# Stick-breaking values of the prompt: value columns stationary, two heads on two halves of the array

**Profile.** The page is one execution under the profiler, slowest core; times in us unless marked ns, Lnnn a source line. Parts: engine busy times, 40 slices in busy tenths (PEclk is TensorE's granted clock), DMA queues, the critical chain, the costliest instruction groups (busy, mean ns, idle before and its releaser), DMA issues. The chain is left out here.

```text
span 3202.4 us, 50812 instructions
## 1 busy us (share of the span) xinstructions
PE 2777.0 (87%) x21040; PEld 2119.2 (66%) x21040; DVE 1598.9 (50%) x2127; ACT 893.5 (28%) x1537; POOL 112.2 (4%) x260
## 2 busy tenths in 40 slices
PE   6989999999978788599788999998998788886995
PEld 5767677677755556478576767766776566555784
DVE  5624345444147677554365444444431656766543
ACT  3122222222234454311131222222221434443111
POOL 0000000000001111000000000000000101110000
PEclk9999999999988888799899999999999767987998
DMA  5467786677321111344344778775762211113434
GB/s 198 147 233 273 257 294 232 226 240 250 120 76 33 38 44 31 130 149 139 108 171 172 269 261 288 264 241 202 248 218 84 69 36 42 32 31 133 161 124 171
DMA packets 315349, 515.21 MB, mean 161 GB/s; under 512 B 40192, under 2 KB 110976, under 8 KB 315136
## 3 DMA queue, kind: packets, MB, share of 16 engines
q1 hardware_dynamic: 315136, 512.17, 47.4%
HBM read 431.86 MB, written 80.22 MB: 160 GB/s over the span
## 5 line engine op out<-in xcount | busy, mean ns | idle before, releaser
L335 PE MATMUL A_acc<-A_w_hi,A_ht_hi 128*128 128x512 f32 x1728 | 721.3, 417 | 41.4 <-DVE A_w_lo L543 19.8
L335 PE MATMUL A_acc<-A_w_lo,A_ht_hi 128*128 128x512 f32 x1728 | 684.4, 396 | 0.0
L335 PE MATMUL A_acc<-A_w_hi,A_ht_lo 128*128 128x512 f32 x1728 | 684.3, 396 | 0.0
L335 PEld LDWEIGHTS A_acc<-A_w_hi,A_ht_hi 128*128 128x128 f32 x1728 | 331.5, 192 | 138.4 <-issue 27.0
L335 PEld LDWEIGHTS A_acc<-A_w_hi,A_ht_lo 128*128 128x128 f32 x1728 | 330.3, 191 | 73.7
L335 PEld LDWEIGHTS A_acc<-A_w_lo,A_ht_hi 128*128 128x128 f32 x1728 | 331.9, 192 | 57.6
L558 DVE STREAM_TRANSPOSE A_kt<-A_kt 128x2048 f32<-128x2048 f32 x128 | 293.1, 2302 | 87.1 <-DMA A_kt<-in_cache_da_k 75.4
L829 PEld LDWEIGHTS B_ov<-B_nat_v,B_wt 128*128 128x128 f32 x1728 | 243.7, 224 | 88.0 <-issue 65.8
L808 PE MATMUL B_sc<-B_kt,B_qt 64*128 64x512 f32 (+3 forms) x768 | 255.9, 630 | 50.7 <-ACT B_ew L869 33.8
L829 PE MATMUL B_ov<-B_nat_v,B_wt 128*128 128x64 f32 (+1 forms) x1728 | 266.6, 315 | 13.6 <-ACT B_wt L853 7.9
L441 ACT ACTIVATE A_stage<-A_acc 128x512 f32<-128x512 f32 x180 | 107.1, 595 | 415.8 <-PE A_acc L335 280.8
(11 more groups left out here) (133 smaller groups left out, 3214.3 us busy)
## 6 DMA issues: line engine op xcount, KB each, us to landing
A_kt<-in_cache_da_k SPq DMA_DIRECT2D x64, 1024.0 KB, 11.1
A_v<-in_cache_da_v SPq DMA_DIRECT2D x64, 1024.0 KB, 6.0
A_kt<-in_cache_sb_k SPq DMA_DIRECT2D x64, 1024.0 KB, 11.4
A_v<-in_cache_sb_v SPq DMA_DIRECT2D x64, 1024.0 KB, 5.7
A_w_raw<-in_w_in SPq DMA_DIRECT2D x96, 512.0 KB, 4.6
tmp_gates<-A_stage SPq DMA_DIRECT2D x72, 256.0 KB, 4.6
D_gate<-tmp_gates SPq DMA_DIRECT2D x72, 256.0 KB, 3.6
D_w_raw<-in_w_merge SPq DMA_DIRECT2D x32, 512.0 KB, 5.9
```

Source lines behind the costliest of these rows:

```text
L335: last = nc.tensor.matmul(acc[:, n % 2, :], h[:, k, rows], w[:, slot, cols], start=(k == 0 and j == 0), stop=(k == KC - 1 and j == 2))
```

**Starting point.**

| what | value |
|---|---|
| time, median of 3 runs (range) | 3205.1 us (3204.2 to 3208.45) |
| span of the profiled execution | 3202.4 us |
| TensorE matmul busy | 2777.0 us (87%) |
| VectorE busy | 1598.9 us (50%) |
| ScalarE busy | 893.5 us (28%) |
| value products of the prompt (L829), matmul busy | 266.6 us, 1728 matmuls |
| transposes of the prompt (L787), matmul busy | 152.8 us, 864 matmuls |

**Task.**

```python
def sb_attn_block(q, k, v, q_pos, k_pos):
    z = jnp.einsum('bqhd,bkhd->bhqk', q, k).astype(jnp.float32) * (HEAD_DIM ** -0.5)
    mask = k_pos[None, :] < q_pos[:, None]
    log_fail = jnp.where(mask, jax.nn.log_sigmoid(-z), 0.0)
    after = lax.cumsum(log_fail, axis=3, reverse=True) - log_fail
    a = jnp.where(mask, jnp.exp(jax.nn.log_sigmoid(z) + after), 0.0)
    return jnp.einsum('bhqk,bkhd->bqhd', a.astype(v.dtype), v)
```

**Patch.** For stick-breaking items the value columns (64 of one head) become the stationary operand and the transposed weights (128 queries) the moving one; the two heads write the lower and the upper 64 partitions of the PSUM tile, block by block in turn. The result stands with value columns on partitions. ScalarE copies it to SBUF (`o_take`), TensorE transposes it into another part of the same PSUM tile (`o_t`), and VectorE copies that out as before. `o_take` stands where `out` stood; `o_t` and `out` come behind the transposes of the next item's weights. Differential items keep their order and their products.

```diff
     def values(n):
         add("values", n)
-        add("out", n)
+        add("out" if n < NP_T else "o_take", n)
+
+    def turn_out(n):
+        if n >= NP_T:
+            add("o_t", n)
+            add("out", n)
...
         merged([(rounds, "prob_t", n, u, j) for u in range(1 if n < NP_T else 2) for j in range((n % NP_T + 4) // 4)])
+        turn_out(n - 1)
     values(ITEMS - 1)
+    turn_out(ITEMS - 1)
...
-                            for u in range(a + 1):
-                                cols = slice(0, P) if a == 0 else slice(u * HD, (u + 1) * HD)
-                                for j in range(qb + 1):
-                                    last = nc.tensor.matmul(ov[:, cols], wt[:, u, j * P:(j + 1) * P], nat_v[a][:, j, cols],
+                            for j in range(qb + 1):
+                                if a == 0:
+                                    last = nc.tensor.matmul(ov[:, 0:P], wt[:, 0, j * P:(j + 1) * P], nat_v[0][:, j, :],
                                                             start=(j == 0), stop=(j == qb))
+                                else:
+                                    for u in range(2):
+                                        half = slice(u * HD, (u + 1) * HD)
+                                        last = nc.tensor.matmul(ov[half, 0:P], nat_v[1][:, j, half], wt[:, u, j * P:(j + 1) * P],
+                                                                start=(j == 0), stop=(j == qb))
                             last.then_inc(S["pv_done"], 1)
+                        elif kind == "o_t":
+                            n = step[1]
+                            pe.wait_ge(S["o_taken"], (h - 1) * NP_T + (n - NP_T + 1))
+                            pe.wait_ge(S["o_ready"], h * ITEMS + n)
+                            nc.tensor.transpose(ov[:, P:2 * P], o_tr[:, :], ident[:, :]).then_inc(S["o_turned"], 1)
...
+                        elif kind == "o_take":
+                            n = step[1]
+                            act.wait_ge(S["pv_done"], h * ITEMS + (n + 1))
+                            if h > 1 or n > NP_T:
+
+                                act.wait_ge(S["o_turned"], (h - 1) * NP_T + (n - NP_T))
+                            nc.scalar.activation(o_tr[:, :], ov[:, 0:P], ACT.Copy).then_inc(S["o_taken"], 1)
...
-                            dve.wait_ge(S["pv_done"], h * ITEMS + (n + 1))
+                            if n < NP_T:
+                                dve.wait_ge(S["pv_done"], h * ITEMS + (n + 1))
+                            else:
+                                dve.wait_ge(S["o_turned"], (h - 1) * NP_T + (n - NP_T + 1))
...
-                                ins = nc.vector.tensor_copy(o_st[:, n % 4, :], ov[:, 0:P])
+                                ins = nc.vector.tensor_copy(o_st[:, n % 4, :], ov[:, P:2 * P])
```

More of the change, by code:

```diff
@@ L685, in phase_attention @@
         names = ["surv_set", "turned", "f_a", "f_v", "raw_ready", "masked",
-                 "qk_done", "max_ready", "s_free", "weights_ready", "pv_done", "o_ready", "dve_step",
+                 "qk_done", "max_ready", "s_free", "weights_ready", "pv_done", "o_ready", "dve_step", "o_taken", "o_turned",
                  "nat_q", "nat_k", "nat_v0", "nat_v1", "ost0", "ost1", "ost2", "ost3"]
@@ L698, in phase_attention @@
         o_st = sbuf("B_o_st", [P, 4, P])
+        o_tr = sbuf("B_o_tr", [P, P])
         sc = psum("B_sc", [P, 2, SEQ])
```

**Effect.** New time over old: 1.0033, so close to no change.

| | before | after |
|---|---|---|
| time, median of 6 runs each | 3206.49 us | 3217.38 us |
| ratio, with its 95% interval | 1 | 1.0033 [1.0022, 1.0045] |
| span of the profiled execution | 3202.4 us | 3213.8 us |
| TensorE matmul busy | 2777.0 us | 2706.7 us |

The kernel became slower by a third of a per cent, some 11 us, while TensorE's busy time fell by 70 us.

A forecast was written before the change was run, and what follows sets the result against it. The prediction took a loop through VectorE, ScalarE and TensorE, not TensorE's work, to set the pace of the stick-breaking attention. Added steps of +20 us and exposed products of -9 us gave +11 us: 3216 us, range 3201 to 3231.

The forecast's parts named there:

- faster case: Whole kernel: about 3192 us if out copy and take find gaps and shorter last products fully advance the next head's start.
- The value products lie outside the loop: Late stick-breaking query blocks: 20 value products take 2.44 us, end before ScalarE frees the bank; TensorE still waits 1.93 us.
- About 70 ns for a product on two halves, 122 ns before: Stick-breaking value products on TensorE: estimated about 70 ns each on two halves against 122 ns, some 3.7 us per 72.
- Take and out copy on the loop in late blocks: Stick-breaking loop: ScalarE's take adds about 0.9 us a pass in 3 or 4 late blocks, VectorE's out copy about 1.7 us.
- The turn itself hides behind VectorE's copy: Stick-breaking loop: TensorE's transpose of the result was claimed hidden behind VectorE's copy, with no cost counted.
- The loop's cost, +20 us: Stick-breaking loop: take, about 0.9 us, and out copy, about 1.7 us a pass, make +20 us over eight passes.
- The gain of 9 us at the pass ends: Last block's 32 products before the next head's transposes: 1.7 us less, minus some 0.6 us waiting, net -9 us over 8 passes.
- the forecast's sum: Whole kernel: the loop's +20 us and the exposed last products' -9 us sum to +11 us.
- the sign: Whole kernel: slower by over 0.2% at chance 0.65, within 0.2% at 0.24, faster by over 0.2% at 0.11.

**Why the prediction was right.**

The main cause of the slowdown is where the added steps stand, not that they exist. These steps are ScalarE's copy of the result to SBUF (the take), TensorE's transpose of it (the turn) and VectorE's copy behind that (the out copy). They had been put on the loop of scan, sigmoids, copies and transposes that sets the pace of the stick-breaking blocks. With the same steps and the same new products, only placed in the engines' waiting time, the kernel took 3184.8 us; as changed it took 3217.4 us, and before the change 3206.5 us. So placement costs about 33 us and hides a gain of about 22 us. The forecast had a faster case, about 3192 us if the take and the out copy found gaps; the change as made gave them none on the loop, and the kernel with the steps moved is that case.

Below, a pass is one slice's two stick-breaking heads, eight passes in all, timed from its first item's first scan to its last item's first scan; a pass end runs from there to the next slice's first transposes. A product is one matmul row of the trace, of which the last block of two heads has 32.

- **The value products lie outside the loop: right.** With the new products alone, without take and turn, the eight passes took 348.0 us in the trace, 349.7 us before. In the changed kernel 20 products took 1.38 us in place of 2.44, and TensorE's wait for the PSUM bank of the next transposes grew from 1.93 to 2.85 us.
- **About 70 ns for a product on two halves, 122 ns before: right.** 1.38 us for 20 is 69 ns each, at a granted clock of 0.94. In these rows of the trace the two heads' products start 3 to 7 ns apart, a pair about every 108 ns, where before one product started about every 112 ns. The Trainium skill says in "TensorE: Matmul & The Clock Gate", section "Why this matters for your kernels", that matmuls with few columns in the stationary operand run at the same time when each output lands in its own column group. The trace agrees, with these pairs.
- **Take and out copy on the loop in late blocks: right.** The item of six key blocks went from 9.08 to 9.45 us, 0.16 us by the take and 0.20 us by the out copy, and with all three steps placed elsewhere it took 9.09 us in the pass that was compared. Each had been counted at its full 0.28 us, but operations that follow each other overlap by about 0.1 us.
- **"The turn itself hides behind VectorE's copy": wrong in the early blocks.** It could not start, since the take stood behind the sigmoids. The items of two, three and four key blocks grew by 0.78, 0.73 and 0.71 us on average where 0.28 us had been counted. With only the take moved they grew by 0.19 to 0.20 us.
- **Not foreseen: TensorE's clock on the loop.** In the item of seven blocks the longer wait left TensorE idle for 4.79 us, and the seven transposes behind it took 1.73 us at half clock in all eight passes; before, they took 0.95 or 0.96 us in six passes and 1.72 or 1.73 us in two. In most passes that item went from 10.34 to 11.48 us.
- **The loop's cost, +20 us: too small.** The passes grew by 378.4 - 349.7 = 28.7 us: the small overlaps took some off, the blocked turn and the clock put more on. The sum also had a slip: seven out copies of 0.28 us make 2.0 us a pass and not 1.7, so the forecast's own rows gave 23 us.
- **The gain of 9 us at the pass ends: too small.** It was 13.6 us from the last block's 32 products, less new waiting for take and turn. In the changed kernel the pass ends are 12.2 us shorter. With the new products alone they are 16.8 us shorter, and the kernel gained 0.65%, about 21 us. Only the last block's 32 products had been counted. The 28 of the block before it matter too: 6.21 us before, 3.25 us after, both at half clock, and before the change the last transposes waited behind them. In the third pass those transposes ended 10.06 us after the last item's first scan before and 9.02 us with the new products. For the last 32 the gain at full clock was nearly lost, 3.76 us to 3.42 us, because they now ran mostly at half clock; in the passes where the old ones also fell into half clock it was 1.0 to 3.4 us (4.71 to 7.06 us against 3.32 to 3.68).

That the measured +11 us is the forecast's sum is luck; the sign rests on the loop. Both terms were too small, +20 against 28.7 us and -9 against -12.2 us. Their measured sum in the trace is +16.5 us, and stretches that the change does not touch were, for no reason that the runs show, 5.0 us shorter in the profiled execution of the changed kernel (1.4 us in the differential halves, 3.6 us outside the prompt's attention). By the timed runs the products alone gave about -21 us, which leaves +32 us for the added steps on top of them (from ratios 1.0033 and 0.9935). The two parts do not add up freely: with the old products, the added steps alone cost 1.95%, 3269.5 us. There the passes grew by 36.0 us and the pass ends by 18.3 us, because old products at half clock, the late out copy that they wait for and the turn follow each other at every pass end; another 10.3 us were in the differential halves, which had not been edited and ran at a mean granted clock of 0.79, against 0.83 before.

The Trainium skill warns in "TensorEngine Tiling (Array Packing)", section "PSUM Bottleneck", that tiling makes TensorE faster but not the evacuation of PSUM. This case agrees: TensorE's busy time fell from 2777.0 to 2706.7 us, and the two copies out of PSUM, with the turn between them, made the kernel slower until they were placed elsewhere.

What stays open: how much of the loop's cost and of the gain at the pass ends is the clock's and how much the steps' and the products' own, since no run held the clock at one level.

**What to carry to other kernels.**

When a faster form of an operation needs extra steps, find the loop that sets the pace and place each step in the wait of its engine; in an in-order list of steps the place alone moved this kernel from 3217.4 to 3184.8 us. Before counting a step as hidden, follow what it waits for on each other engine: the turn was short, but the copy that feeds it stood behind two heads' sigmoids. And work taken from an engine that waits comes back only where that engine is last, here at the two last blocks of a pass: with the new products alone 16.8 us of the trace's gain were at the pass ends and 1.7 us in the passes.

**What the runs showed of the hardware.**

- TensorE's granted clock stood at one of two levels, 1.2 and 2.4 GHz, and work removed from it could be given back through the clock: the last 32 products took 3.76 us in the old form at a granted clock of 1.00, and 3.29 us in the new form at 0.58.
- The length of TensorE's idle time alone did not tell the level. Seven transposes took 0.96 us after 2.10 us of idle before the change and 1.73 us after 4.79 us in the changed kernel. With the new products alone they took 0.95 us after 3.33 us. With all steps moved they followed 3.09 or 3.10 us of idle in every pass, and took 0.95 us in four passes, 1.73 us in two, and 1.03 and 1.37 us in the other two.
- A copy of 128x128 that takes 0.28 us by its own row delayed the next operation on ScalarE by only 0.16 us and on VectorE by only 0.20 us.
